# Hybrid decoder step: low halves of the scan stage's weights on VectorE instead of GpSimd, with the order of loads and outputs changed

### Which function is being tuned?

```python
u = rmsnorm(x, norm_w)                        # 1024 prompt tokens + 8 sample tokens, width 1024
proj = u @ w_in                               # here: columns mz (1024) and gr (3 x 1024)
# chunked scan: chunks of 128 tokens, 4 groups of 8 heads x 64, state 128
scores = einsum('bclgn,bcsgn->bclsg', cf, bf)
y_diag = einsum('bclgn...', scores[..., None] * lmat, xdt)
st     = einsum('bclgn,bclghp->bcghpn', bf, xdt * decay[..., None])
h      = total[..., None, None] * h + st      # the state, chunk after chunk
y_off  = einsum('bclgn,bcghpn->bclghp', cf, h_prev) * exp(cs)[..., None]
y      = y_diag + y_off + d_skip * xs         # the skip product
y_s    = gated_rmsnorm(y, z, ssm_norm_w) @ w_s_out
```

### What does the change do?

The low halves of the 32 main tiles are subtracted on VectorE instead of GpSimd: tile g+1's in group g, between the sample tokens' piece and the outputs. The skip product moves from the outputs to a place ahead of the sample tokens' piece. After `summed`, VectorE scales the state first and adds to it third, ahead of the second step of `yv`. SyncE loads a group's own inputs ahead of the weight tile g+2, where it had loaded the tile first.

```diff
 def load_group(c, last=False):
     for g in range(GROUPS):
-        if not (last and g >= 2):
-            load_w(sp, main_tile(c2, g2), cols_of(MAIN[g2], c2))
         sp.wait_ge(summed[b], u + OPEN)
...
+        if not (last and g >= 2):
+            load_w(sp, main_tile(c2, g2), cols_of(MAIN[g2], c2))
         if g % 2 == 0:
...
 # GpSimd
-with pool.Fori(0, NCH) as c:
-    for m in range(4):
-        low_w(main_tile(c, m))
...
 # VectorE
+def skip_part(c, g):
+    n = c * 4 + g
+    dve.wait_ge(gyn_ready, n + OPEN)
+    dve.tensor_tensor(heads(gy), heads(xt), bcast(dskip[...], HD), ALU.mult).then_inc(y_step, 1)
 def outputs(c, g):
-    dve.wait_ge(gyn_ready, n + OPEN)
-    dve.tensor_tensor(heads(gy), heads(xt), bcast(dskip[...], HD), ALU.mult).then_inc(y_step, 1)
     dve.wait_ge(summed[b], u + 1 + OPEN)
+    dve.tensor_tensor(heads(hT[:, g, :]), heads(hT[:, g, :]), bcast(sm[:, 2, :], HD), ALU.mult).then_inc(h_scaled, 1)
     dve.tensor_tensor(heads(yv), heads(pm[3][:]), bcast(sm[:, 1, :], HD), ALU.mult).then_inc(y_step, 1)
-    dve.tensor_tensor(heads(hT[:, g, :]), heads(hT[:, g, :]), bcast(sm[:, 2, :], HD), ALU.mult).then_inc(h_scaled, 1)
+    dve.wait_ge(h_scaled, n + 1)
+    dve.tensor_tensor(hT[:, g, :], hT[:, g, :], pm[0][:], ALU.add).then_inc(h_added, 1)
     dve.wait_ge(y_step, n * 4 + 2)
     dve.tensor_tensor(yv, yv, pm[4][:], ALU.add).then_inc(y_step, 1)
-    dve.wait_ge(h_scaled, n + 1)
-    dve.tensor_tensor(hT[:, g, :], hT[:, g, :], pm[0][:], ALU.add).then_inc(h_added, 1)
...
+def low_main(c, m):
+    t = main_tile(c, m)
+    dve.wait_ge(w_high[t[1]], t[0] + 1)
+    dve.tensor_tensor(wlo[t[1]][:], raw[t[1]][:], whi[t[1]][:].bitcast(F32), ALU.subtract).then_inc(w_split[t[1]], 1)
 def dve_group(c, g, last=False):
     operands(c, g)
+    skip_part(c, g)
     if g % 2 == 0:
         sample_step(c, g)
     else:
         sample_output(c, g - 1)
+    if not last:
+        low_main(c if g < GROUPS - 1 else c + 1, (g + 1) % GROUPS)
     outputs(c, g)
...
+low_main(0, 0)
 decays(0, 0)
```

More of the change, by code:

```diff
@@ L580, in load_group @@
                     b, u = g % 2, c * 2 + g // 2
-                    if not (last and g >= 2):
-                        c2, g2 = c if g < 2 else c + 1, (g + 2) % GROUPS
-                        load_w(sp, main_tile(c2, g2), cols_of(MAIN[g2], c2))
                     sp.wait_ge(summed[b], u + OPEN)
@@ L591, in load_group @@
                                  .rearrange("a h t -> a (h t)").to_broadcast([P, HG * CH])).then_inc(group_in[b], 16)
+                    if not (last and g >= 2):
+                        c2, g2 = c if g < 2 else c + 1, (g + 2) % GROUPS
+                        load_w(sp, main_tile(c2, g2), cols_of(MAIN[g2], c2))
                     if g % 2 == 0:
@@ L1472, in operands @@
                 dve.tensor_tensor(mm_, seg, scm.unsqueeze(1).to_broadcast([P, HG, CH]), ALU.mult).then_inc(m_ready, 1)
+            def skip_part(c, g):
+                n = c * 4 + g
+                dve.wait_ge(gyn_ready, n + OPEN)
+                dve.tensor_tensor(heads(gy), heads(xt), bcast(dskip[:, g * HG:(g + 1) * HG], HD), ALU.mult).then_inc(y_step, 1)
             def outputs(c, g):
                 n, b, u = c * 4 + g, g % 2, c * 2 + g // 2
-                dve.wait_ge(gyn_ready, n + OPEN)
-                dve.tensor_tensor(heads(gy), heads(xt), bcast(dskip[:, g * HG:(g + 1) * HG], HD), ALU.mult).then_inc(y_step, 1)
                 dve.wait_ge(summed[b], u + 1 + OPEN)
+                dve.tensor_tensor(heads(hT[:, g, :]), heads(hT[:, g, :]), bcast(sm[:, 2, :], HD), ALU.mult).then_inc(h_scaled, 1)
                 dve.tensor_tensor(heads(yv), heads(pm[3][:]), bcast(sm[:, 1, :], HD), ALU.mult).then_inc(y_step, 1)
-                dve.tensor_tensor(heads(hT[:, g, :]), heads(hT[:, g, :]), bcast(sm[:, 2, :], HD), ALU.mult).then_inc(h_scaled, 1)
+                dve.wait_ge(h_scaled, n + 1)
+                dve.tensor_tensor(hT[:, g, :], hT[:, g, :], pm[0][:], ALU.add).then_inc(h_added, 1)
                 dve.wait_ge(y_step, n * 4 + 2)
                 dve.tensor_tensor(yv, yv, pm[4][:], ALU.add).then_inc(y_step, 1)
-                dve.wait_ge(h_scaled, n + 1)
-                dve.tensor_tensor(hT[:, g, :], hT[:, g, :], pm[0][:], ALU.add).then_inc(h_added, 1)
                 dve.wait_ge(y_step, n * 4 + 3)
```

### What does the profiler show before the change?

How to read it: one execution, slowest core, us unless ns; L and a number is a source line. 1 busy time by engine, 2 the same in 40 slices (tenths; PEclk the granted TensorE clock), 3 DMA queues, 4 the chain that set the end, 5 groups by cost and what they waited for, 6 DMA issues and landing times.

```text
span 2113.3 us, 40546 instructions
## 1 busy us (share of the span) xinstructions
PE 1987.7 (94%) x13954; PEld 1898.0 (90%) x13954; DVE 1220.9 (58%) x2038; ACT 811.8 (38%) x1508; POOL 964.1 (46%) x600
## 2 busy tenths in 40 slices
PE   3799999999999999895999999999979999999998
PEld 2799999999999999885889898989869999999986
DVE  6444544544544444494888888888762456664333
ACT  6344444444433333331556666666521202100021
POOL 5687887888777777291111111111032322333800
PEclk9999999999999999997999999999989999999999
DMA  4133323333312121246556656656485688654221
GB/s 132 53 109 106 104 99 114 100 105 114 97 53 80 51 68 51 89 129 192 186 181 200 201 180 193 201 181 208 148 280 160 193 288 229 233 179 139 71 100 71
DMA packets 343394, 299.47 MB, mean 142 GB/s; under 512 B 19416, under 2 KB 305736, under 8 KB 342274
## 3 DMA queue, kind: packets, MB, share of 16 engines
q1 hardware_dynamic: 268930, 201.14, 31.6%
q10 hardware_dynamic: 74410, 97.68, 13.7%
HBM read 222.50 MB, written 76.49 MB: 141 GB/s over the span
## 4 chain that ended last, share of the span: by engine, by line
PE 83%; DVE 6%; issue 6%; POOL 2%; DMA 2%; ACT 1%; ACTq 0%; SPq 0%; POOLq 0%; DVEq 0%
PE pm L1755 29%; PE acc L211 29%; PE acc L1755 8%; PE pm L1949 5%; PE pm L1850 3%; DVE arena L1480 2%; POOL wlo L797 2%; PE pm L1851 1%; PE pm L1848 1%; PE pm L1896 1%; PE pm L1879 1%; PE pm L1831 1%; PE pm L1843 1%; PE pm L1819 1%; DVE arena L1484 1%
## 5 line engine op out<-in xcount | busy, mean ns | idle before, releaser
L211 PE MATMUL acc<-uhi,whi 128*128 128x344 f32 x1560 | 519.8, 333 | 26.0 <-POOL wlo L797 21.7
L211 PE MATMUL acc<-ulo,whi 128*128 128x344 f32 x1560 | 500.5, 321 | 0.0
L211 PE MATMUL acc<-uhi,wlo 128*128 128x344 f32 x1560 | 500.1, 321 | 0.0
L737 POOL TENSOR_TENSOR blo<-wraw,bhi 128x512 fp32r<-128x512 f32 x240 | 343.2, 1433 | 154.7 <-ACT bhi L842 154.7
L797 POOL TENSOR_TENSOR wlo<-raw,whi 128x1024 fp32r<-128x1024 f32 x48 | 127.9, 2675 | 507.0 <-ACT whi L1001 507.0
L211 PEld LDWEIGHTS acc<-uhi,whi 128*128 128x128 f32 x1560 | 295.5, 189 | 35.2 <-issue 34.9
L211 PEld LDWEIGHTS acc<-uhi,wlo 128*128 128x128 f32 x1560 | 295.0, 189 | 7.9 <-issue 7.7
L211 PEld LDWEIGHTS acc<-ulo,whi 128*128 128x128 f32 x1560 | 295.1, 189 | 0.0
L1755 PE MATMUL pm<-slo,bhi 128*128 128x258 f32 x960 | 272.2, 284 | 0.0
L1755 PE MATMUL pm<-shi,bhi 128*128 128x258 f32 x960 | 271.8, 283 | 0.0
L1755 PE MATMUL pm<-shi,blo 128*128 128x258 f32 x960 | 271.7, 283 | 0.0
(11 more groups left out here) (310 smaller groups left out, 4220.3 us busy)
## 6 DMA issues: line engine op xcount, KB each, us to landing
wraw<-in_w_in SPq DMA_DIRECT2D x80, 512.0 KB, 4.7
raw<-in_w_in SPq DMA_DIRECT2D x33, 512.0 KB, 4.2
stage<-s_g SPq DMA_DIRECT2D x32, 516.0 KB, 4.9
arena<-s_cs SPq DMA_DIRECT2D x32, 512.0 KB, 5.2
s_g<-stage ACTq DMA_DIRECT2D x24, 516.0 KB, 2.8
s_xbc<-room ACTq DMA_DIRECT2D x24, 512.0 KB, 2.7
raw<-in_w_mem_kv SPq DMA_DIRECT2D x16, 512.0 KB, 3.9
arena<-s_xbc SPq DMA_DIRECT2D x32, 256.0 KB, 4.3
```

The lines of the kernel that those rows point to most:

```text
L211: mm = pe.matmul(out, w[r][:, k, :], a[:, k, c0:c0 + n], start=k == 0 and s == 0, stop=k == KT - 1 and s == 2)
L737: pool.tensor_tensor(slot(blo, j), source_of(b, j), slot(bhi, j).bitcast(F32), ALU.subtract).then_inc(b_split, 1)
```

### How long did it take before?

| | |
|---|---|
| time, median of 3 (lowest to highest) | 2117.96 us (2115.17 to 2118.31) |
| profiled execution, its time and its span | 2115.46 us, 2113.3 us |
| mean granted clock of TensorE | 0.984 of full speed |
| busy, share of the span: PE, DVE, ACT, GpSimd (POOL) | 94%, 58%, 38%, 46% |
| chain that ended last: PE, DVE, issue, POOL | 83%, 6%, 6%, 2% |

### Did it help?

Change in run time: -1.1%.

The changed kernel takes 2093.84 us, the median of four runs (2092.95 to 2099.08), against 2118.14 us of the kernel before (2115.17 to 2119.08, four runs). The ratio is 0.9893 with a 95% interval of 0.9874 to 0.9912, so 18.6 to 26.7 us are gone. I had forecast 2104 us with a range of 2097 to 2112: the direction was right, the gain was too small.

What follows compares the result with a forecast made beforehand. The prediction took TensorE to bound the scan stage, waiting on VectorE's addition to the state. Its sum was 2118 - 16.5 + 3 - 1 = 2103.5 us, given as 2104 us, range 2097 to 2112.

Steps and rivals of the forecast that it cites:

- What bounds the stage, and that the wait goes: Scan stage: TensorE is the bound, and its wait for VectorE's addition to the state should go in all 16 pairs.
- The size of that wait, 16 times 1.03 us = 16.5 us: Turn of the next group's inputs: the wait, seen 14 times in the window at 1.03 us, saves 16.5 us.
- A new wait of 0.2 us in each pair of groups, 3 us in all: Ahead of TensorE's next projection after even groups: VectorE's added subtraction, 1.22 us against 1.57, allowed to cost 3 us.
- About 1 us at the stage's start: TensorE's 21.7 us wait for the first low half: VectorE's shorter subtraction gives about 1 us.
- The changed order of loads costs nothing: SyncE's loads: the new order should cost nothing, as the tile is wanted a group later.
- The state's addition two operations after the products instead of three: VectorE's outputs: the state's addition comes one operation sooner, counted with the removed collision in the 16.5 us gain.

### Why was the prediction right in direction and short in size?

The main cause is that GpSimd's subtraction for the weights lay across VectorE's scaling of the state and held it, and with it TensorE, which needs the state's addition before it can turn the next inputs. In the kernel before, the scaling took 2.85 to 2.92 us in most even groups, where it takes 0.7 us undisturbed. The proof is the run that left the subtraction on GpSimd and the rest as before, and only let it wait until the state was added: it took 2097.41 us, and its scan stage 523.0 us, against 543.65 us before and 522.93 us in the changed kernel.

The forecast of 2104 us was 10.2 us too long: 4.2 us lie in the size of the wait that went, 3 in a new wait that did not come, 1.5 at the stage's start; the rest is no larger than the scatter of the runs.

- **What bounds the stage, and that the wait goes.** Right. The prediction said that TensorE is the bound and that its wait for the state's addition should vanish. After the change no such wait is left, and a group takes 16.47 us, TensorE's own work.
- **The size of that wait, 16 times 1.03 us = 16.5 us.** This term was too small by 4.2 us, the largest part of the miss. The list of waits that it was read from ended before the stage did. In the whole stage there were 17 waits: 14 after even groups, and three after odd ones (two in the first chunk, one in the last), where the forecast had none. And a wait costs more than its length: the four turns behind it add 0.63 us to the chain, where in a stream they overlap the product ahead and add 0.44. The stage became 543.65 - 522.93 = 20.7 us shorter, 1.22 us for each of the 17.
- **A new wait of 0.2 us in each pair of groups, 3 us in all.** This was the step that failed: no such wait came. The forecast set the subtraction of 1.22 us against 0.77 us of idle time and 0.8 us that odd groups would give back once GpSimd's subtraction no longer held an operation there, and held that TensorE wants the weights before VectorE would begin its outputs. The 0.8 us was twice the mean hold of that operation, 0.41 us over a stretch in which two odd groups had no such hold. In a settled odd group the fifth operation behind the products took 1.70 us where the free one takes 0.69, so 1.0 us comes back. Room of 0.77 + 1.0 us against 1.22 leaves 0.55 us, and the trace after has VectorE idle for 0.56 us behind the low half of an even group. That TensorE wants the weights sooner was right: its first product with the tile starts 0.13 us after the low half's end. The wait of the forecast was thus missed by little, and how much more work on VectorE would have brought it no run shows.
- **About 1 us at the stage's start.** Too small. The first subtraction fell from 2.35 to 1.24 us, as forecast, but the inputs asked for earlier also removed the first turn's wait of 1.43 us for them. The four traces with the old order of loads have such a wait of 1.4 to 2.5 us, and the two with the new order have none. From the first product to the first turn it is 989.05 - 982.66 = 6.39 us after and 988.62 - 980.70 = 7.92 before.
- **The changed order of loads costs nothing.** It cost nothing and gained the 1.4 us at the start; but the reason given (the tile is wanted a group later) missed what it is for. With the subtraction on VectorE, a weight load waits for it a whole group longer than for GpSimd's, and whatever stands behind in SyncE's queue waits too. With the old order of loads put back the kernel took 2210.13 us (one run), slower than before the change.
- **The state's addition two operations after the products instead of three.** The prediction counted it as part of the gain. Without VectorE's new order, but with the subtraction moved, the kernel took 2095.48 us and the stage 522.9 us: it is worth nothing beside the move. Alone, with the subtraction on GpSimd, it gave 2102.55 us, since the scaling then mostly starts ahead of GpSimd; in 6 groups it was late by 0.03 to 0.19 us, was held, and TensorE waited.

With the terms as measured, 20.7 us for the waits, 1.1 us for the first subtraction and 1.4 us for the first inputs, the sum is 2118.1 - 23.2 = 2094.9 us, beside 2093.84 measured. That they agree to 1 us is partly luck: the terms come from one trace of each kernel, and between the traces at hand the stage starts at 985.95 to 990.03 us, and what follows it takes 581.0 to 585.4 us.

The Trainium skill, page "SBUF — State Buffer", section "Who interferes with whom", states that a VectorE instruction with two SBUF inputs contends with a GpSimd instruction that reads SBUF, that one with at most one SBUF input does not outside the two-port modes, and that the order of issue decides which of the two blocks. The traces here agree in each point: additions that read PSUM take 0.68 us beside GpSimd's subtraction, and the scaling takes 2.85 us when it starts 0.08 us behind and 0.69 us when it starts ahead.

### What carries over to other kernels?

When a short VectorE operation shows a mean far above others of its size, look in the timeline at what GpSimd does beside it; if it is on the critical path, moving the moment of GpSimd's work (here one wait) can be worth as much as moving the work. When a step is delayed by a group, look at every load queue that waits for it, and put the loads that others need sooner ahead of that wait. Price a wait by the period with and without it, not by its listed length, and take an averaged row apart by kind of group before adding it up.

### What did the runs show of the hardware that I had not expected?

A VectorE operation that reads PSUM is not held at all beside GpSimd's subtraction (0.68 us). One of 512 elements with both inputs in SBUF that starts behind it ends about 0.55 us behind GpSimd's end, which is most of its free run of 0.69 us: it seems to do next to nothing until then. A small one is held as well: one of 8 elements took 1.63 us, where it takes 0.16 us free. In the same way GpSimd's subtraction took 2.39 us when it started first, and 2.68 us when it started while a VectorE operation with two SBUF inputs was under way.

TensorE's four turns added 0.63 us to the chain behind a wait, against 0.44 us in a stream, so 17 waits of about 1.0 us each cost some 1.22 us each.
